# Output steps of an attention stage's last tile sent later, weight splits moved behind transposes, and the ends and starts of the sublayers rebuilt

## Chip, cores and metric

The kernel runs on one core of a Trainium2 chip. The metric is the device time of one launch in microseconds; lower is better. One execution was also recorded by the hardware profiler. The core's engines are TensorE (PE, matrix products and transposes), VectorE (DVE), ScalarE (ACT), GpSimd (POOL) and SyncE (SP, which only issues transfers here).

## What is computed

One step of a two-layer streaming encoder on 1,024 prompt tokens and 8 x 16 sample tokens (1,152 columns in all), model width 1,024, in float32.

```python
for l in range(2):
    h = ada_norm(x, c, ...)                 # RMSNorm * (1 + scale) + shift
    y = even_mixer(h) if l == 0 else odd_mixer(h)   # attention, then @ w_out
    x = x + gate * y
    h = ada_norm(x, c, ...)
    x = x + gate * conv_ffn(h)              # @ w_up, causal conv of width 3, silu(g) * a, @ w_down
y = rmsnorm(x, final_g)
```

The even mixer has four heads of differential attention (A) and eight of sliding-window attention with sinks and rotary embedding (B); the odd mixer has sixteen heads of chunk-band attention with a relative bias (C).

## The kernel before

**Numbers.** Each float32 product is made of three: `mm3` (L84) multiplies high half by high half, high by low, and low by high. Every operand is therefore split: ACT copies it to the high half (`split_high`, L177), DVE subtracts to get the low half (`split_low`, L184). Weights come in chunks of 128 x 1,024 (512 KB) through a ring of raw buffers (`Ring`, L148): SP loads a chunk when the low half of the chunk before it in the same buffer is made.

**Stages.** `encoder` (L2322) runs setup, attention AB, FFN 0, attention C, FFN 1, finish. Each is a block of its own: all engines meet at its end, and no load for the next stage is issued before that. The activations `xT` stay on chip, feature-major, in 8 column blocks of 128 features (called columns below) by 1,152 tokens.

**Start of a sublayer** (`mod_dve` L545, `mod_act` L531, `spread_pe` L523). ACT takes the root of the mean squares (L514). DVE multiplies the sample columns by their gains (L549), then takes the reciprocal (L520) and builds a diagonal (L555); PE spreads it over the partitions (L527, L528); DVE scales columns 0 and 1 (L562), makes the low half of the first weight chunk, then the low half of column 0 (L567), and so on. PE's first product needs the low half of column 0 and of the first chunk.

**Attention** (`attention`, L1139). A tile is a pair of heads (or one differential head): tiles 0 to 3 are A, 4 to 7 B, 8 to 15 C. While a tile's scores, softmax, transposes and values run, PE also makes the q, k, v projections of the next tile. `tile_steps` (L1045) writes the order out: for each unit u of 128 queries scores `S`, values `V`, transposes of the probabilities `T`, outputs `O`, factors `FA`, and between them whole numbers, slots of a certain weight, into which the fill steps `F` (eight k-steps for each third of the tokens) are dealt evenly. All engines walk the same list. In the loop over units there are two slots a unit, `one` between the scores and the transposes, `two` behind the first transposes, the outputs and the factors. When a projection is complete, its weight split `W` is due in the next slot and, for q and k of A and B, the three parts of the rotation `R` in the three slots after that; in the code before `one` and `two` both take due steps:

```python
        one, two = ([0], [0]) if last and u < 3 else ([4], [4])
        ...
        if upto > sent or sent == len(todo):
            steps += due.pop(0)
            due.append([])
```

**The last tile** of a stage fills with the output projection (`P`, 8 chunks, 7 k-steps for each third, L1591) of the seven tiles before it. Those outputs were spilled to memory and are restored (L1365) once the last spill is out, which waits for the low half of tile 6's (14's) last outputs. The slots of units 0 to 2 have weight 0; the first `P` step comes in slot `one` of unit 3 and waits for six of the seven restored tiles. Its k = 7 part, whose input is the last tile itself, is made at the end (L1796): for each of 8 columns nine matmuls, all tokens, into three banks. DVE adds them to `xT` (`residual`, L597: two small operations for the samples, L601 and L603, one for the prompt, L604), ACT squares the column (L483), DVE adds squares together (L494), and PE sums over the features (`sums_pe`, L497: nine matmuls a group, one per 128 tokens).

**Groups of squares.** Attention sums four buffers: columns 0+1+2 after column 5, then 3+4+5, 6 and 7 at the end. The FFN sums three at the end: 0+...+5, 6, 7.

**POOL** exchanges the halves of q and k for the rotation by transfers (L1542), computes a power for each A unit, and issues the cache loads (L1419).

## Time and profile before

| | |
|---|---|
| runs (3) | 3791.2, 3787.69, 3777.33 us; median 3787.69 |
| profiled execution | 3792.35 us, span 3790.8 |
| mean granted clock of PE | 0.948 |
| busy: PE / DVE / ACT / POOL | 3449.8 (91%) / 2121.2 (56%) / 1344.2 (35%) / 479.5 (13%) |
| attention AB, FFN 0, attention C, FFN 1 | about 190 to 1072, to 1944, to 2898, to 3769 |

A timeline row gives start, duration, engine, line, operation, output and inputs, shapes, and in brackets how long the engine stood before it and what ended that. PEclk is the granted clock as a share of 2.4 GHz, so 0.50 is 1.2 GHz. Names with `_AB` belong to the even attention stage, with `_C` to the odd one. A low half's name ends in `l` or `low` (`hl`, `Wl`, `actl`).

### The profile page before, as it was taken

The numbers are of one execution on the slowest core, as the hardware profiler recorded it, in microseconds if no ns is written. First come the engines' busy times: TensorE is split into PE (matmuls) and PEld (weight loads), VectorE is DVE, ScalarE is ACT, GpSimd is POOL, SyncE is SP. The second block draws the span as 40 slices with busy tenths as digits, with TensorE's granted clock in tenths as the row PEclk, the third lists the DMA queues.
The fourth block names the chain that finished last, engine by engine and source line by source line (L and its number), as shares of the span: only waits on it lengthen the run. The fifth ranks groups of instructions, "written<-read, shape, count | busy, mean of one in ns | idle before, by whom it ended". The sixth has DMA issues, their size and how long they took to land. (4 is left out here: it accounts for less than half of the span.)

```text
span 3790.8 us, 54306 instructions
## 1 busy us (share of the span) xinstructions
PE 3449.8 (91%) x20953; PEld 2039.6 (54%) x20953; DVE 2121.2 (56%) x3554; ACT 1344.2 (35%) x2665; POOL 479.5 (13%) x1018
## 2 busy tenths in 40 slices
PE   6978888685989999999989898899798999999998
PEld 3545555453655555555555555555465555555555
DVE  5665555554465555555565555555456555555555
ACT  5744555443232122212234444545332222122221
POOL 1012332221100000000001122222210000000000
PEclk8889999897989999999989999999898999999998
DMA  9723232123111111111022333333521111111111
GB/s 346 267 78 96 68 92 81 54 71 105 37 51 40 40 45 40 44 40 45 29 70 65 114 121 117 125 125 125 182 62 34 46 43 38 49 40 39 40 45 56
DMA packets 222127, 303.87 MB, mean 80 GB/s; under 512 B 24339, under 2 KB 174151, under 8 KB 221314
## 3 DMA queue, kind: packets, MB, share of 16 engines
q1 hardware_dynamic: 191938, 190.39, 15.4%
q0 software_dynamic: 30016, 111.15, 9.6%
q8 instruction: 112, 1.84, 0.2%
q14 instruction: 61, 0.50, 0.0%
HBM read 264.76 MB, written 63.95 MB: 87 GB/s over the span
## 5 line engine op out<-in xcount | busy, mean ns | idle before, releaser
L96 PE MATMUL psum<-h,ffn_high 128*128 128x512 f32 (+1 forms) x2016 | 986.6, 530 | 2.8 <-ACT u L890 2.8
L98 PE MATMUL psum<-hl,ffn_high 128*128 128x512 bf16 (+1 forms) x2016 | 614.7, 338 | 0.0
L100 PE MATMUL psum<-h,ffn_low 128*128 128x512 bf16 (+1 forms) x2016 | 561.6, 332 | 0.0
L96 PE MATMUL psum<-actr,ffn_high 128*128 128x512 f32 (+1 forms) x960 | 472.4, 532 | 7.3 <-DVE xT L604 7.3
L96 PEld LDWEIGHTS psum<-h,ffn_high 128*128 128x128 f32 x2016 | 389.5, 193 | 82.2 <-ACT u L890 3.0
L98 PEld LDWEIGHTS psum<-hl,ffn_high 128*128 128x128 bf16 x2016 | 196.5, 97 | 411.4 <-issue 355.2
L86 PE MATMUL psum<-h,attC_high 128*128 128x384 f32 x744 | 353.5, 475 | 33.0 <-DMA hl<-act_low_dram 14.8
L950 DVE TENSOR_SCALAR y<-u,cvT 128x1168 f32<-128x1168 f32 x88 | 78.1, 888 | 516.1 <-ACT u L895 515.9
L86 PE MATMUL psum<-h,attAB_high 128*128 128x384 f32 x648 | 312.0, 482 | 27.4 <-DMA hl<-act_low_dram 12.8
L98 PE MATMUL psum<-actl,ffn_high 128*128 128x512 bf16 (+1 forms) x960 | 295.2, 341 | 0.0
L182 ACT CAST ffn_high<-ffn_raw 128x1024 fp32r<-128x1024 f32 x130 | 137.2, 1055 | 397.5 <-PE psum L100 388.3
L889 ACT COPY u<-psum 128x1024 f32<-128x1024 f32 x88 | 89.3, 1015 | 517.1 <-PE psum L100 516.4
L100 PE MATMUL psum<-actr,ffn_low 128*128 128x512 bf16 (+1 forms) x960 | 269.6, 335 | 0.0
L87 PE MATMUL psum<-hl,attC_high 128*128 128x384 bf16 x744 | 257.4, 346 | 0.0
L88 PE MATMUL psum<-h,attC_low 128*128 128x384 bf16 x744 | 253.1, 340 | 0.0
L604 DVE SCALAR_TENSOR_TENSOR xT<-psum,mod,xT 128x1024 f32<-128x1024 f32 x192 | 245.3, 1278 | 0.0
L87 PE MATMUL psum<-hl,attAB_high 128*128 128x384 bf16 x648 | 226.9, 350 | 0.0
L88 PE MATMUL psum<-h,attAB_low 128*128 128x384 bf16 x648 | 222.9, 344 | 0.0
L96 PEld LDWEIGHTS psum<-actr,ffn_high 128*128 128x128 f32 x960 | 187.4, 195 | 45.2 <-DVE xT L604 9.8
L736 POOL COPY so<-u 128x2 f32<-128x2 f32 x88 | 18.0, 204 | 1517.6 <-ACT u L890 1517.6
L98 PEld LDWEIGHTS psum<-actl,ffn_high 128*128 128x128 bf16 x960 | 94.2, 98 | 196.3 <-issue 170.0
L86 PEld LDWEIGHTS psum<-h,attC_high 128*128 128x128 f32 x744 | 145.5, 196 | 89.1 <-issue 49.6
(514 smaller groups left out, 7262.3 us busy)
## 6 DMA issues: line engine op xcount, KB each, us to landing
ada_raw<-in_ada_w SPq DMA_DIRECT2D x48, 1024.0 KB, 8.4
ffn_raw<-in_w_up SPq DMA_DIRECT2D x88, 512.0 KB, 3.7
ffn_raw<-in_w_down SPq DMA_DIRECT2D x44, 512.0 KB, 3.5
raw_C<-in_cache_c_k POOLq DMA_DIRECT2D x64, 256.0 KB, 4.3
raw_C<-in_cache_c_v POOLq DMA_DIRECT2D x64, 256.0 KB, 3.4
out_ck_s<-in_cache_c_k POOLq DMA_DIRECT2D x8, 1984.0 KB, 9.0
out_cv_s<-in_cache_c_v POOLq DMA_DIRECT2D x8, 1984.0 KB, 14.5
attC_raw<-in_w_in_odd SPq DMA_DIRECT2D x24, 512.0 KB, 5.3
```

The lines of the kernel that those rows point to most:

```text
L86: pe.matmul(out, w, x, start=start, stop=False, skip_group_check=True)
L87: pe.matmul(out, top(w), xl, start=False, stop=False, skip_group_check=True)
L88: return pe.matmul(out, wl, top(x), start=False, stop=stop, skip_group_check=True)
L96: return pe.matmul(out, w, x[:, lo:hi], start=first and start, stop=last and stop, skip_group_check=True)
L98: return pe.matmul(out, top(w), xl[:, lo:hi], start=first and start, stop=last and stop, skip_group_check=True)
L100: return pe.matmul(out, wl, top(x[:, lo:hi]), start=first and start, stop=last and stop, skip_group_check=True)
L182: act.copy(self.buffers(c)[0][:, :], self.raw[c % self.raws][:, :]).then_inc(self.high[s], 1)
L604: return dve.scalar_tensor_tensor(out=G.xT[:, n, 0:SEQ], in0=y[:, 0:SEQ], scalar=G.mod[:, a, 16 + n, 0:1], in1=G.xT[:, n, 0:SEQ], op0=ALU. ...
L736: pool.tensor_copy(so[:, 2 * g + j, 0:2], U[g][:, SEQ:SEQ + 2])
L889: act.copy(U[gate][:, 2:2 + SEQ], ps[:, 3 * gate:3 * gate + 2, :].rearrange("p b n -> p (b n)"))
L950: ch.then(dve.tensor_scalar(y[:, 0:n], u[:, 2:2 + n], cv[:, l, 2, bass.ds(f, 1)], cv[:, l, 3, bass.ds(f, 1)], ALU.mult, ALU.add))
```

## The change

1. In the last tile the slots of units 0 to 4 (even stage) or 0 to 3 (odd) have weight 0, so that the first output step comes in slot `one` of unit 5 or 4.
2. Slots `one` are of a class `Plain`, and due splits and rotations are never put there, in any tile; they come in slots `two` and in those of the two sample groups.
3. The last chunk's products at the end of attention are made for the samples of all 8 columns first, into two banks, added by two DVE operations; then for the prompt alone, two banks a column.
4. Squares are summed in new groups: attention 0+1 (after column 4), 2+3 (after 6), 4+5, 6+7; FFN 0+1+2+3 (before its last column), 4+5, 6+7.
5. Two raw buffers are shared by all rings. At the end of attention SP loads the first two `w_up` chunks of the FFN, at the end of FFN 0 the q and k chunks of attention C.
6. `mod_dve`: the sample multiplication (L549) and the first low split come behind the diagonal instead of ahead of the reciprocal and behind the first two scalings.

```diff
...
-SQ_AT = {"att": (0, 1, 2, 3, 1, 2, 4, 1), "ffn": (0, 1, 2, 1, 2, 1, 3, 2)}
-SQ_INTO = {"att": {1: 0, 2: 0, 4: 3, 5: 3}, "ffn": {1: 0, 2: 0, 3: 0, 4: 0, 5: 0}}
+SQ_GROUPS = {"att": ((0, 1), (2, 3), (4, 5), (6, 7)), "ffn": ((0, 1, 2, 3), (4, 5), (6, 7))}
+SQ_AT = {"att": (0, 1, 2, 3, 1, 3, 4, 3), "ffn": (0, 1, 2, 3, 1, 2, 3, 2)}
 SQ_BASE = (None, 0, 4, 9, 13)
 LAG = 4
 
 
+def group_head(stage, n):
+
+    return next(g[0] for g in SQ_GROUPS[stage] if n in g)
+
+
 def added(stage, m, n):
 
-    return SQ_BASE[m] + sum(x <= n for x in SQ_INTO[stage])
+    return SQ_BASE[m] + sum(x != group_head(stage, x) for x in range(n + 1))
 
 
...
+    head = group_head(stage, n) if n >= 0 else n
+    if head != n:
+        into = sq[SQ_AT[stage][head]]
         dve.wait_ge(S.sq_ready, KT * (m - 1) + n + 1)
-        if added(stage, m, n) > added(stage, m, 0) + 1:
+        if added(stage, m, n) > SQ_BASE[m] + 1:
             dve.wait_ge(S.sq_added, added(stage, m, n) - 1)
         dve.tensor_tensor(into, into, sq[SQ_AT[stage][n]], ALU.add).then_inc(S.sq_added, 1)
 
 
-def sums_pe(pe, S, G, stage, m, sq, n, first, last):
-
-    if n in SQ_INTO[stage].values() or n == 0:
-        pe.wait_ge(S.sq_added, added(stage, m, max(x for x in SQ_INTO[stage] if SQ_INTO[stage][x] == SQ_AT[stage][n])))
+def sums_pe(pe, S, G, stage, m, sq, g):
+
+    group = SQ_GROUPS[stage][g]
+    first, last = g == 0, g == len(SQ_GROUPS[stage]) - 1
+    if len(group) > 1:
+        pe.wait_ge(S.sq_added, added(stage, m, group[-1]))
     else:
-        pe.wait_ge(S.sq_ready, KT * (m - 1) + n + 1)
+        pe.wait_ge(S.sq_ready, KT * (m - 1) + group[0] + 1)
     for t in range(TB):
-        mm = pe.matmul(G.psum[:, 7, t:t + 1], sq[SQ_AT[stage][n]][:, t * P:(t + 1) * P], G.ones[:, 0:1],
+        mm = pe.matmul(G.psum[:, 7, t:t + 1], sq[SQ_AT[stage][group[0]]][:, t * P:(t + 1) * P], G.ones[:, 0:1],
                        start=(first and t == 0), stop=(last and t == TB - 1), skip_group_check=True)
     if last:
         mm.then_inc(S.sums, 1)
...
-    scaled_s = ch.mark(dve.tensor_tensor(t4, x4, G.gs[:, m, :, 1:NC9].unsqueeze(3).broadcast_to([P, KT, NB, NS]), ALU.mult))
     if m:
         rstd_dve(dve, S, G, m)
     dve.wait_ge(S.rstd9, m + 1)
@@ -554,6 +562,8 @@
     for lo, hi in ((0, 4), (4, TB)):
         dve.tensor_tensor(d3[:, lo:hi, :], ident.unsqueeze(1).broadcast_to([P, hi - lo, P]),
                           G.rstd9[:, lo:hi].unsqueeze(2).broadcast_to([P, hi - lo, P]), ALU.mult).then_inc(S.diag, 1)
+    scaled_s = ch.mark(dve.tensor_tensor(t4, x4, G.gs[:, m, :, 1:NC9].unsqueeze(3).broadcast_to([P, KT, NB, NS]), ALU.mult))
+    ring.split_low(dve, c)
     dve.wait_ge(S.root, m + 1)
 
     def scaled(k):
@@ -570,7 +580,6 @@
 
     scaled(0)
     scaled(1)
-    ring.split_low(dve, c)
     low(0)
     ring.split_low(dve, c + 1)
     scaled(2)
...
+def first_up(ins, x):
+
+    l, gate = x // 2, x % 2
+    return ins["w_up"][l].rearrange("(k p) n -> p k n", p=P)[:, :, gate * HALO:gate * HALO + P]
+
+
+def first_odd(ins, x):
+
+    return ins["w_in_odd"][0].rearrange("(k p) n -> p k n", p=P)[:, :, x * D:x * D + P]
+
+
+def rows_by_k(raw):
+
+    return raw[:, :].rearrange("p (k n) -> p k n", k=KT)
+
+
...
             def body(i):
                 c, t = chunks(i)
-                up(i, c, t, 0, 0)
+                early = isinstance(i, int) and i == 0
+                if not early:
+                    up(i, c, t, 0, 0)
                 c += 1
                 if not isinstance(i, int):
                     down(i - 1, c, t, 0)
                     down(i - 1, c + 1, t, 1)
                     c += 2
-                up(i, c, t, 0, 1)
+                if not early:
+                    up(i, c, t, 0, 1)
                 up(i, c + 1, t, 1, 0)
                 up(i, c + 2, t, 1, 1)
 
@@ -702,6 +730,12 @@
                 down(i, c, 0, 0)
                 down(i, c + 1, 0, 1)
                 c += 2
+            if l == 0:
+                for x in range(2):
+                    j = (AB_CHUNKS + x) % 2
+                    c = fb + FCH - 3 + j
+                    sp.wait_ge(ring.low[c % 3], c // 3 + 1)
+                    sp.dma_start(rows_by_k(G.raws[j]), first_odd(ins, x)).then_inc(S.t_landed[j], 16)
 
...
+                    if is_last(i) and n == 6:
+                        pe.wait_ge(S.st_evac, NG * (l + 1))
+                        sums_pe(pe, S, G, "ffn", m + 1, sq, 0)
 
...
-            pe.wait_ge(S.st_evac, NG * (l + 1))
-            for n in (0, 6, 7):
-                sums_pe(pe, S, G, "ffn", m + 1, sq, n, n == 0, n == 7)
+            for g in (1, 2):
+                sums_pe(pe, S, G, "ffn", m + 1, sq, g)
 
...
+            squares_dve(dve, S, "ffn", m + 1, sq, KT - 1)
 
 
...
+class Plain(int):
+
+    pass
 
 
...
-        one, two = ([0], [0]) if last and u < 3 else ([4], [4])
+        one, two = ([Plain(0)], [0]) if last and u < (5 if kind == "B" else 4) else ([Plain(4)], [4])
...
-        if upto > sent or sent == len(todo):
+        if not isinstance(s, Plain) and (upto > sent or sent == len(todo)):
             steps += due.pop(0)
             due.append([])
...
-        ring = Ring(nc, ctx, f"att{kinds}", 2, S.t_landed, S.t_high, S.t_low, S.t_used)
+        ring = Ring(nc, ctx, f"att{kinds}", 2, S.t_landed, S.t_high, S.t_low, S.t_used, shared=G.raws)
...
+                    if odd and T == T0 - 1 and s[1] != "v":
+                        return
...
+            for x in range(2):
+                sl, n = ring.at(next(c for c in (cb + total - 2, cb + total - 1) if c % 2 == x))
+                sp.wait_ge(ring.low[sl], n + 1)
+                sp.dma_start(rows_by_k(G.raws[x]), first_up(ins, 2 * odd + x)).then_inc(S.f_landed[x], 16)
 
...
-                        pe.wait_ge(S.out_evac, 4 * KT * odd + i - 1)
+                        pe.wait_ge(S.out_evac, (4 * KT + 1) * odd + i - 1)
...
             for n in range(KT):
-                pe.wait_ge(S.out_evac, 4 * KT * odd + 3 * KT + max(0, n - 1))
-                mm = mm9(pe, ps, 3 * (n % 2), w[:, n * P:(n + 1) * P], wl[:, n * P:(n + 1) * P],
-                         h[:, 7, :], hl[:, 7, :], True, True)
+                mm = mm3(pe, ps[:, 4 + n // 4, n % 4 * P:(n % 4 + 1) * P], w[:, n * P:(n + 1) * P], wl[:, n * P:(n + 1) * P],
+                         h[:, 7, SEQ:TOK], hl[:, 7, SEQ:TOK], n % 4 == 0, n % 4 == 3)
+            mm.then_inc(S.out_ready, 1)
+            for n in range(KT):
+                if n != 1:
+                    pe.wait_ge(S.out_evac, (4 * KT + 1) * odd + 3 * KT + n)
+                for b in range(2):
+                    lo, hi = COLS[b]
+                    mm = mm3(pe, ps[:, 2 * (n % 2) + b, :], w[:, n * P:(n + 1) * P], wl[:, n * P:(n + 1) * P],
+                             h[:, 7, lo:hi], hl[:, 7, lo:hi], True, True)
                 mm.then_inc(*((S.out_ready, 1) if n < KT - 1 else (S.t_used[(cb + total - 1) % 2], 1)))
-                if n == 5:
-                    sums_pe(pe, S, G, "att", m + 1, sq, 0, True, False)
-            for n in (3, 6, 7):
-                sums_pe(pe, S, G, "att", m + 1, sq, n, False, n == 7)
+                if n in (4, 6):
+                    sums_pe(pe, S, G, "att", m + 1, sq, n // 2 - 2)
+            for g in (2, 3):
+                sums_pe(pe, S, G, "att", m + 1, sq, g)
 
 
         @block.scalar
...
+            dve.wait_ge(S.out_ready, 3 * KT * odd + 2 * KT + 1)
+            gated = tail.rearrange("p (n b q) -> p n b q", n=KT, b=NB)
+            ch.then(dve.tensor_tensor(gated, ps[:, 4:6, :].rearrange("p x (n b q) -> p (x n) b q", n=4, b=NB),
+                                      G.mod[:, a, 16:24, 1:NC9].unsqueeze(3).broadcast_to([P, KT, NB, NS]), ALU.mult))
+            x = G.xT[:, :, SEQ:TOK]
+            dve.tensor_tensor(x, x, tail.rearrange("p (n t) -> p n t", n=KT), ALU.add).then_inc(S.out_evac, 1)
             for n in range(KT):
                 if n < KT - 1:
-                    dve.wait_ge(S.out_ready, (3 * KT - 1) * odd + 2 * KT + n + 1)
+                    dve.wait_ge(S.out_ready, 3 * KT * odd + 2 * KT + 1 + n + 1)
                 else:
                     ring.done(dve, cb + total - 1)
-                residual(dve, ch, S, G, n, a, 3 * (n % 2), rtmp[:, n % 2, :]).then_inc(S.out_evac, 1)
+                x = G.xT[:, n, 0:SEQ]
+                dve.scalar_tensor_tensor(out=x, in0=ps[:, 2 * (n % 2):2 * (n % 2) + 2, :].rearrange("p b n -> p (b n)"),
+                                         scalar=G.mod[:, a, 16 + n, 0:1], in1=x, op0=ALU.mult,
+                                         op1=ALU.add).then_inc(S.out_evac, 1)
                 squares_dve(dve, S, "att", m + 1, sq, n - 1)
+            squares_dve(dve, S, "att", m + 1, sq, KT - 1)
...
+        G.raws = [sb(f"raws{j}", [P, D]) for j in range(2)]
         G.h = sb("h", [P, KT, TOK], F32R)
         G.hl = sb("hl", [P, KT, TOK], BF16)
         attention(nc, S, G, ins, outs, "AB")
```

## Rows read from the trace of the kernel before

**Rows 1.** PE's timeline, last tile of each attention stage: start, us, instruction, idle before.

```profile
932.21 0.66 PE L86 MATMUL psum<-h,attAB_high 128*128 128x384 f32 x1 [12.78 <-DMA hl<-act_low_dram]
...
2731.68 0.66 PE L86 MATMUL psum<-h,attC_high 128*128 128x384 f32 x1 [14.84 <-DMA hl<-act_low_dram]
...
2740.47 0.48 PE L86 MATMUL psum<-h,attC_high 128*128 128x384 f32 x1
...
2740.99 0.48 PE L86 MATMUL psum<-h,attC_high 128*128 128x384 f32 x1
```

**Rows 2.** Table of waits of PE: us in total, times, longest.

```profile
PE psum L1660 <- DVE Wl_C L2034: 13.9, 8, 2.0
```

**Rows 3.** ACT's timeline, third tile of the odd stage.

```profile
2239.01 1.03 ACT L182 CAST attC_high<-attC_raw 128x1024 fp32r<-128x1024 f32 x1
...
2239.94 1.06 ACT L1893 CAST W_C<-psum 128x512 fp32r<-128x512 f32 x2
...
2248.76 1.07 ACT L1893 CAST W_C<-psum 128x512 fp32r<-128x512 f32 x2 [1.20 <-PE psum L1660]
```

**Rows 4.** DVE's timeline, the same place.

```profile
2240.07 1.23 DVE L188 TENSOR_TENSOR attC_low<-attC_raw,attC_high 128x1024 bf16<-128x1024 f32 x1 [1.99 <-ACT attC_high L182]
...
2241.21 1.28 DVE L2034 TENSOR_TENSOR Wl_C<-psum,W_C 128x512 bf16<-128x512 f32 x2
```

**Rows 5.** Windows: length, busy us (count) of PE, PEld, DVE, ACT, POOL; PEclk, DMA share, GB/s.

```profile
2240.00:2242.00 2.00, 0.08 (x1) 0.00 (x0) 1.93 (x3) 1.42 (x5) 0.00 (x0) 1.00 0.00 0
2244.00:2246.00 2.00, 2.00 (x9) 0.90 (x6) 1.97 (x5) 0.53 (x1) 0.00 (x0) 0.50 0.18 54
```

**Rows 6.** PE's timeline, second tile of the even stage.

```profile
400.65 0.30 PE L86 MATMUL psum<-v_AB,W_AB 128*128 128x128 f32 x1 [1.66 <-DVE actl_AB L2059]
```

**Rows 7.** DVE's timeline, end of the even attention stage and start of its FFN.

```profile
1060.50 0.28 DVE L601 TENSOR_TENSOR E_AB<-psum,mod 128x128 f32<-128x128 f32 x1
...
1061.03 1.28 DVE L604 SCALAR_TENSOR_TENSOR xT<-psum,mod,xT 128x1024 f32<-128x1024 f32 x1
...
1071.74 1.23 DVE L549 TENSOR_TENSOR y<-xT,gs 128x1024 f32<-128x1024 f32 x1 [9.43 <-PEq L1141]
```

**Rows 8.** PE's timeline, ends of attention and FFN, start of the FFN.

```profile
1053.37 2.06 PE L504 MATMUL psum<-ones,f_q_AB 128*128 128x1 f32 x18
...
1067.43 3.98 PE L504 MATMUL psum<-ones,f_k_AB 128*128 128x1 f32 x18
...
1083.06 0.77 PE L86 MATMUL psum<-h,ffn_high 128*128 128x512 f32 x1 [4.99 <-DVE hl L567]
...
1935.43 7.79 PE L504 MATMUL psum<-ones,y 128*128 128x1 f32 x36
```

**Rows 9.** ACT's timeline, the same end and start.

```profile
1062.34 1.16 ACT L483 ACTIVATE f_k_AB<-xT 128x1152 f32<-128x1152 f32 x1 [1.82 <-DVE xT L604]
...
1071.71 0.27 ACT L514 ACTIVATE root<-psum,columns 128x9 f32<-128x9 f32 x1 [6.70 <-PEq L1141]
```

**Rows 10.** ACT's timeline, exponentials in the last tiles.

```profile
917.73 0.51 ACT L1948 ACTIVATE E_AB<-E_AB,st_AB 128x256 f32<-128x256 f32 x1 [1.81 <-DVE st_AB L2128]
...
922.49 0.51 ACT L1948 ACTIVATE E_AB<-E_AB,st_AB 128x256 f32<-128x256 f32 x1 [2.39 <-DVE st_AB L2128]
...
951.81 0.51 ACT L1948 ACTIVATE E_AB<-E_AB,st_AB 128x256 f32<-128x256 f32 x1 [3.31 <-DVE st_AB L2128]
...
960.43 0.51 ACT L1948 ACTIVATE E_AB<-E_AB,st_AB 128x256 f32<-128x256 f32 x1 [3.24 <-DVE st_AB L2128]
...
2745.15 0.83 ACT L1948 ACTIVATE E_C<-E_C,st_C 128x640 f32<-128x640 f32 x1 [4.32 <-DVE st_C L2128]
...
2755.44 0.83 ACT L1948 ACTIVATE E_C<-E_C,st_C 128x640 f32<-128x640 f32 x1 [4.33 <-DVE st_C L2128]
```

**Rows 11.** DVE's timeline, tile 5 of the even stage.

```profile
805.90 0.58 DVE L2064 TENSOR_TENSOR actl_AB<-psum,actr_AB 64x128 bf16<-64x128 f32 x2
```

**Rows 12.** POOL's timeline, tile 5 of the even stage.

```profile
813.85 1.99 POOL L1542 DMA_DIRECT2D sw_AB<-f_k_AB  x4 [2.27 <-ACT f_k_AB L1846]
```

More of the change, by code:

```diff
@@ L148, with __init__ @@
 class Ring:
-    def __init__(self, nc, ctx, tag, size, landed, high, low, used, n=1024, raws=None, first=0):
+    def __init__(self, nc, ctx, tag, size, landed, high, low, used, n=1024, raws=None, first=0, shared=()):
         self.size, self.landed, self.high, self.low, self.used = size, landed, high, low, used
         self.raws, self.first = raws or size, first
-        self.raw = [ctx.enter_context(nc.sbuf_tensor(f"{tag}_raw{s}", [P, n], F32)) for s in range(self.raws)]
+        self.raw = list(shared) + [ctx.enter_context(nc.sbuf_tensor(f"{tag}_raw{s}", [P, n], F32))
+                                   for s in range(len(shared), self.raws)]
         self.w = [ctx.enter_context(nc.sbuf_tensor(f"{tag}_high{s}", [P, n], F32R)) for s in range(size)]
@@ L619, in sb @@
             return ctx.enter_context(nc.sbuf_tensor(f"{name}{l}", shape, dt))
[L621 removed]
+        ring = Ring(nc, ctx, f"ffn{l}", 3, S.f_landed, S.f_high, S.f_low, S.f_used, first=FBASE // 3, shared=G.raws)
         actr, actl = sb("actr", [P, 2, TOK], F32R), sb("actl", [P, 2, TOK], BF16)
@@ L1178, in attention @@
         sq = [F["q"][:, :], F["k"][:, :], F["v"][:, :], E[:, 0:TOK], sw[:, :]]
+        tail = E[:, 1280:2304] if odd else E[:, 2048:3072]
         a = m
@@ L1989, in final @@
             def final(n):
-                act.wait_ge(S.out_evac, 4 * KT * odd + 3 * KT + n + 1)
+                act.wait_ge(S.out_evac, (4 * KT + 1) * odd + 3 * KT + 1 + n + 1)
             squares_act(act, S, G, "att", m + 1, sq, final)
@@ L2176, in out_third @@
                 else:
-                    dve.wait_ge(S.out_ready, (3 * KT - 1) * odd + 2 * n + b + 1)
+                    dve.wait_ge(S.out_ready, 3 * KT * odd + 2 * n + b + 1)
                 upto = min(hi, SEQ)
```

3 lines of the change are left out of this document (removed).

## The prediction

> **What bounds the kernel now.** The page's table of busy time comes first: TensorE (PE) is busy for nine tenths of the span and no other engine for much over half, so only time in which PE stands still, or runs at the lower of its two clock levels, can be won. The table of waits of PE and the timelines say where that is. Four kinds of places matter for this change.
>
> (1) The start of the output projection in the last tile of each attention stage. PE stands 12.78 us and 14.84 us there until the rows that were spilled to memory have landed [rows 1]. Those are its longest waits. Its queue is in order, so attention work that is ready behind the first output step waits too.
>
> (2) The middle tiles of the odd stage. Seven times PE waits nearly 2 us for a low half of the probabilities before the third piece of transposes of unit 4 (8 waits of this kind, 13.9 us together, 2.0 the longest) [rows 2]. ScalarE (ACT) has a 1.03 us weight split just ahead of the copy of the probabilities [rows 3], VectorE (DVE) its 1.23 us half of the same split just ahead of their low half [rows 4]. PE does 0.08 us of work in 2 us, and two microseconds later its granted clock is 0.50, that is 1.2 GHz instead of 2.4 [rows 5]. The even stage's A tiles show the same split as a wait of 1.66 us [rows 6].
>
> (3) The end of each sublayer: residual adds on DVE [rows 7], then column sums of squares on PE. A group of nine sums takes 2.06 us at the full clock and 3.98 at the lower one [rows 8].
>
> (4) The start of the next sublayer, a pure chain: root on ACT [rows 9], DVE with a multiplication of the sample columns ahead of the reciprocal [rows 7], spread on PE, scaling, high half, low half, and only then PE's first product [rows 8].
>
> **Part 1, output steps later.** The last tile of the even stage now sends its first output step behind the scores of unit 5 instead of unit 3, that of the odd stage behind unit 4. The landing does not move: the spill waits for the same low half, and the transfers fill the queues. So what is won is the attention work that PE can do while it stood. Without output steps a unit of the even tile comes every 4.8 us (917.73 to 922.49), so two more fit into 12.78 us and PE still waits some 3 us. With them a unit takes 8.62 us (951.81 to 960.43) [rows 10]; 13 output steps of three products, 0.52 us each (2740.47 to 2740.99) [rows 1], are 6.8 of that. A unit's own work is 1.8 to 2.0 us, two units **4.0 us**. In the odd tile a full unit takes 10.29 us [rows 10], less 6.8 is 3.5; unit 4 has one piece of transposes and two blocks of values less, I take **2.8 us**. The same output steps are spread over fewer slots; the total does not change and PE is full there. Bounds for the two: 4 us (a unit at the low clock takes longer than I think) and 10 us (denser filling also closes some later waits).
>
> **Part 2, splits and rotations behind the transposes.** Only a weight split that came between scores and transposes moves: one in each of the 12 tiles that fill q, k and v, and in five of them the three parts of q's rotation, which also go to every second slot. In the odd tile the copy of the probabilities could start at 2239.01 instead of 2239.94, and its low half some 0.6 us later instead of at 2241.21: 1.6 us sooner, which leaves about 0.4 of PE's wait. The split is not gone, it now stands on DVE between the normalisation of unit 5 and the low half of the third piece; PE will find itself waiting there, for 1.2 to 1.3 us, at the values of unit 4, and the maxima of unit 6 come only 0.4 us sooner. But the copy that waited 1.20 us for PE's transposes (2248.76) [rows 3] no longer does, since PE comes there at full clock. 0.4 + 1.2 = 1.6 us for a tile. Seven tiles make 11.2; I take **10.6 us**, as the clock need not fall behind each of these waits. Bounds: 0.4 us each (3 us), and wait and clock in full, some 3.6 each (25 us).
>
> That the lost clock counts is read from the rows: the product after the wait runs at 0.50. The Trainium skill ("TensorE: Matmul & The Clock Gate", Part 1: The HAM clock gate) advises to leave the ramp out of a model, as under 1% of a typical span. By that rule this term would be 0.4 us a tile and the total some 29 us instead of 37; the same page (HAM oscillation) prices a throttled stretch at half its length, which is nearer to what I do.
>
> In the four A tiles with a full fill the 1.66 us wait [rows 6] has the same cause; the split then stands where the first part of the rotation stood, and this goes where the third did. I take 1.5 each, **6.0 us**; bounds 0 and 4 each, since the clock is low behind some of them. Tile 5 gives **1.0**. The delayed rotation is needed only by the copy of q in the second group and by the exchange of k's rows; its cover is shown below.
>
> **Part 3, ends of attention.** Before, the last residual starts at 1061.03 [rows 7], its square ends at 1063.5 [rows 9], the sums at 1067.43 + 3.98 = 1071.41 [rows 8]. Now each of 8 columns costs DVE 1.2 us instead of 1.2 + 0.53 (1060.50 to 1061.03), 4.2 less, against two operations on all sample columns, 1.25 each by the nearest row (L549, 1.23) [rows 7]. That is 1.7 us sooner, but one more group of sums (2.06) stands before PE's last column. I take the last residual to end at 1061.5, 0.8 sooner. Behind it: square 1.16, an addition that is new on this path (1.3, as a residual of like size), one group of sums at the low clock 3.98 and some 0.3 of signals, to 1068.2: 3.2 to 3.4 us less, **6.8 us** for two stages. Bounds 1 each (the columns give nothing) and 5.3 each (the last sums at full clock).
>
> **Part 4, ends of the FFN.** Three groups behind the last column were 2.06 + 7.79 us [rows 8]. Now one (2.06) comes before the last column, which thus ends that much later, and behind it stand residual 1.8, square 1.2, addition 1.35, one cold group 3.9 and signals: 10.3 instead of 9.9. The second group is hidden under the residual. **-0.4** each, **-0.8 us**; bounds -1.5 and +1.9 each.
>
> **Part 5, starts.** The root ends at 1071.98 [rows 9], the reciprocal follows L549, which ends at 1072.9 [rows 7]: 0.8 us won, and L549 fits into DVE's wait for the spread. The first low split (1.23) [rows 4] goes there too, as its weights landed in the stage before; it stood between scaling and the first low half, on which PE waits at 1083.06 [rows 8]. 2.0 us for each of three stages. DVE is ahead of PE by little afterwards, so the shift lasts. In the first stage the weights cannot be early; between 0 and 2.0 I take 0.6. **6.6 us.** The six early loads cost SP nothing that anyone waits for: they are the last entries of its queue, behind the last splits of the stage, when the transfers are idle.
>
> **Sum:** 4.0 + 2.8 + 10.6 + 6.0 + 1.0 + 6.8 - 0.8 + 6.6 = 37.0 us. The profiled execution took 3792.35 (span 3790.8), so 3755.4 for it; it stands 4.7 above the median of the runs, 3787.69, so **3750.7, forecast 3751 us**. 0.5% (19 us) is about what can be told from no change.
>
> **Rivals.**
> (a) The gap that the split opens behind unit 5 takes the clock down as the old one did. For it: 0.4 and 1.3 us of standing within 5 us. Against it: single waits of 1.2 us later in the same tiles are followed by full clock. Then the odd tiles give 0.4 each: 29 us or less, 3760. Chance 0.20. (The page's advice on the ramp would lead to the same time.)
> (b) The clock comes back wherever a wait goes, in the A tiles too: near the upper bounds, 45 to 55 us, 3738. Chance 0.12.
> (c) The ends and the splits only trade places with other waits (ACT's and DVE's chain is as long as PE's work): part 1 and part 5 stay, under 19 us, 3772. Chance 0.08.
> (d) Slower: the rotation. Its third part frees the buffer into which GpSimd (POOL) exchanges k's rows. It will now run behind the output step at 805.90 [rows 11], to about 808; POOL starts the exchange at 813.85, when ACT has evacuated k [rows 12]. There are 6 us of slack. From there on each microsecond holds POOL's queue, with the cache loads behind it, and PE. To eat 37 us and 19 more over five tiles it would have to be 17 us late in each: 3807. Chance 0.03.
> (e) The early weights do not land before the boundary, since the load waits for the last split: three starts give 0.8 each, 3755. Chance 0.02.
> Forecast: 0.55.
>
> **The numbers.** Faster by over 0.5% are the forecast, (a), (b) and (e): 0.89; within it (c): 0.08; slower (d): 0.03. The range takes in (a) and the better half of (b), and half of the bounds of part 2: 3730 to 3768.
>
> **What would show it.** In the profile after: the waits for the landing down to about 3 and 9 us; the waits before the third transposes gone from PE's table and shorter ones before the values of unit 4; granted clock 1.0 in the odd tiles; two groups of sums between the last columns; PE's first product 11.4 us after the root reduced to 9.4. It would be wrong if PE's work between the landing and the end of the last tile grew, if the low-clock stretches stayed, or if DVE or POOL waited for exchanges.

## The result, and the profile after

| | before | changed |
|---|---|---|
| first measurement, median | 3787.20 us (4 runs) | 3748.97 us (4 runs, 3739.40 to 3764.63) |
| ratio, 95% interval | | 0.9906, 0.9877 to 0.9935 |
| second measurement, median | 3786.37 us (24 runs) | 3752.80 us (6 runs, 3740.80 to 3761.02) |
| ratio, 95% interval | | 0.9910, 0.9887 to 0.9934 |
| profiled execution: time, span, clock | 3792.35, 3790.8, 0.948 | 3764.63, 3763.1, 0.949 |

The forecast was 3751 us. The changed kernel's profiled execution is the slowest of its first four, 16 us above their median; why that is turned out to be the main thing to learn here.

**What came as read.** PE's timeline of the last tiles (columns as in [rows 1]); the waits of 12.78 and 14.84 us are these now, where about 3 and 9 were expected:

```profile
921.72 0.66 PE L86 MATMUL psum<-h,attAB_high 128*128 128x384 f32 x1 [1.75 <-DMA hl<-act_low_dram]
...
2715.75 0.66 PE L86 MATMUL psum<-h,attC_high 128*128 128x384 f32 x1 [11.67 <-DMA hl<-act_low_dram]
```

PE's table of waits (us in total, times, longest). What was 13.9 us in 8 waits at the third transposes [rows 2] is 4.0 in 14, and the values of the probabilities (L116) have 22.8 us in 22 waits where they had 17.0 in 15:

```profile
PE psum L116 <- DVE Wl_C L2089: 22.8, 22, 1.3
PE psum L1708 <- DVE Wl_C L2089: 4.0, 14, 0.4
```

In one odd tile (units 4 and 5, PE's timeline) the 1.96 us wait of [rows 5]'s place has become the two that were forecast, 0.36 and, for the values of unit 4, 0.83 where 1.2 to 1.3 was expected:

```profile
2215.57 0.41 PE L1708 MATMUL psum<-consts,E_C 128*128 128x128 f32 x2 [0.36 <-DVE Wl_C L2089]
2219.41 0.38 PE L116 MATMUL psum<-W_C,v_C 128*128 128x256 f32 x1 [0.83 <-DVE Wl_C L2089]
```

The end of even attention and the start of its FFN answer to [rows 8]. Two groups of sums, 1038.16 and 1042.91, stand ahead of the last column's products now; the third, 1046.29, runs right behind them, and PE waits 2.06 us for the last addition; the root follows at 1054.43, and PE's first product comes 9.47 us behind it instead of 11.35. The end of FFN 0 has one group behind the last addition (1922.07, 4.00 us), where the row of before had 7.79 us of groups:

```profile
1038.16 2.06 PE L513 MATMUL psum<-ones,f_q_AB 128*128 128x1 f32 x18
...
1042.91 2.06 PE L513 MATMUL psum<-ones,f_v_AB 128*128 128x1 f32 x18
...
1046.29 2.06 PE L513 MATMUL psum<-ones,f_k_AB 128*128 128x1 f32 x18
1050.42 3.71 PE L513 MATMUL psum<-ones,sw_AB 128*128 128x1 f32 x18 [2.06 <-DVE sw_AB L501]
...
1063.90 0.77 PE L86 MATMUL psum<-h,ffn_high 128*128 128x512 f32 x1 [3.97 <-DVE hl L577]
...
1922.07 4.00 PE L513 MATMUL psum<-ones,y 128*128 128x1 f32 x18 [2.59 <-DVE y L501]
```

The k exchange of tile 5 starts behind ACT's copy of k with the same 2.27 us wait as before [rows 12]; the delayed rotation holds up nobody:

```profile
805.10 2.00 POOL L1590 DMA_DIRECT2D sw_AB<-f_k_AB  x4 [2.27 <-ACT f_k_AB L1901]
```

**What did not.** Here are the seven odd tiles with a full fill, each from its first exponential to the next tile's. The windows give length, busy us (and count) of PE, PEld, DVE, ACT and POOL, then PEclk, DMA share, GB/s; changed kernel first:

```profile
1985.69:2082.93 97.24, 86.94 (x629) 57.84 (x630) 56.91 (x131) 48.92 (x111) 23.50 (x43) 1.00 0.35 107
2082.93:2185.49 102.56, 93.70 (x637) 62.04 (x635) 56.92 (x131) 48.93 (x111) 23.59 (x43) 0.93 0.39 124
2185.49:2288.11 102.62, 93.47 (x634) 61.75 (x632) 56.90 (x131) 48.92 (x111) 23.52 (x43) 0.93 0.37 115
2288.11:2390.89 102.78, 93.38 (x633) 61.73 (x632) 56.94 (x131) 48.93 (x112) 23.51 (x43) 0.93 0.37 115
2390.89:2493.94 103.05, 93.41 (x632) 61.83 (x632) 56.92 (x131) 48.92 (x111) 23.55 (x43) 0.93 0.37 114
2493.94:2591.20 97.26, 86.96 (x630) 57.87 (x631) 56.89 (x131) 48.93 (x112) 23.54 (x43) 1.00 0.37 113
2591.20:2688.46 97.26, 87.35 (x634) 58.08 (x633) 56.90 (x131) 48.92 (x111) 23.53 (x43) 1.00 0.38 121
```

Kernel before, second and third of these tiles:

```profile
2112.61:2210.36 97.75, 86.72 (x630) 57.82 (x630) 56.88 (x131) 48.82 (x111) 23.55 (x43) 1.00 0.36 111
2210.36:2309.38 99.02, 88.57 (x634) 58.72 (x633) 56.87 (x131) 48.92 (x111) 23.49 (x43) 0.98 0.38 119
```

The same work takes 97.3 us where the clock is granted throughout and 102.6 to 103.1 where its mean is 0.93. Before, it took 99.0 at 0.98 in nearly every tile. The odd tiles of this execution are thus slower than before by 3.6 us in sum (699.2 to 702.8), where 10.6 less was forecast. The 0.93 is one stretch at about half clock near the tile's end. It begins right behind two waits of PE that the tiles at 1.00 have too, to the hundredth. PE's timeline, a tile at 0.93 and then one at 1.00:

```profile
2167.14 0.77 PE L1703 MATMUL psum<-consts,E_C 128*128 128x128 f32 x5 [1.05 <-DVE E_C L2223]
2169.54 0.33 PE L86 MATMUL psum<-W_C,v_C 128*128 128x128 f32 x1 [1.11 <-DVE Wl_C L2089]
...
2578.14 0.77 PE L1703 MATMUL psum<-consts,E_C 128*128 128x128 f32 x5 [1.05 <-DVE E_C L2223]
2580.54 0.33 PE L86 MATMUL psum<-W_C,v_C 128*128 128x128 f32 x1 [1.11 <-DVE Wl_C L2089]
```

And windows of 14 us from there (columns as above):

```profile
2171.00:2185.00 14.00, 14.00 (x80) 9.90 (x80) 4.65 (x7) 4.13 (x7) 0.00 (x0) 0.54 0.79 278
...
2578.00:2592.00 14.00, 11.75 (x113) 9.09 (x113) 8.27 (x15) 7.16 (x15) 2.58 (x5) 1.00 0.89 296
```

Equal waits, different clock. Low-clock stretches that stay were one of the prediction's own signs of being wrong, and here they stayed. So the result could not be read as the sum of its parts from one execution, and the experiments were timed in many.

### The profile page after: what moved, and what is told of

Read it like the earlier page. It is cut to its first block and busy times, and to the rows that moved or that the text cites. A ratio compares the mean times of both kernels' runs of the same rounds, so it can differ in the third digit from the quotient of the medians.

```text
span 3763.1 us, 54278 instructions
## 1 busy us (share of the span) xinstructions
PE 3452.9 (92%) x20953; PEld 2039.0 (54%) x20953; DVE 2119.7 (56%) x3526; ACT 1344.5 (36%) x2665; POOL 482.1 (13%) x1018
## 3 DMA queue, kind: packets, MB, share of 16 engines
q1 hardware_dynamic: 191938, 190.39, 15.6%
## 5 line engine op out<-in xcount | busy, mean ns | idle before, releaser
L86 PE MATMUL psum<-h,attC_high 128*128 128x384 f32 (+1 forms) x768 | 366.7, 478 | 31.3 <-DMA hl<-act_low_dram 11.7
L86 PE MATMUL psum<-h,attAB_high 128*128 128x384 f32 (+2 forms) x672 | 323.0, 481 | 19.6 <-DVE hl L577 8.7
L87 PE MATMUL psum<-hl,attC_high 128*128 128x384 bf16 (+1 forms) x768 | 267.7, 349 | 0.0
L88 PE MATMUL psum<-h,attC_low 128*128 128x384 bf16 (+1 forms) x768 | 263.7, 343 | 0.0
L87 PE MATMUL psum<-hl,attAB_high 128*128 128x384 bf16 (+2 forms) x672 | 235.8, 351 | 0.0
L88 PE MATMUL psum<-h,attAB_low 128*128 128x384 bf16 (+2 forms) x672 | 232.1, 345 | 0.0
L613 DVE SCALAR_TENSOR_TENSOR xT<-psum,mod,xT 128x1024 f32<-128x1024 f32 x176 | 224.8, 1277 | 0.0
L183 ACT CAST ffn_high<-ffn_raw 128x1024 fp32r<-128x1024 f32 x42 | 44.2, 1052 | 379.9 <-PE psum L100 379.9
```

Of the source, the lines that this page charges most:

```text
L86: pe.matmul(out, w, x, start=start, stop=False, skip_group_check=True)
L87: pe.matmul(out, top(w), xl, start=False, stop=False, skip_group_check=True)
L88: return pe.matmul(out, wl, top(x), start=False, stop=stop, skip_group_check=True)
L183: act.copy(self.buffers(c)[0][:, :], self.raw[c % self.raws][:, :]).then_inc(self.high[s], 1)
L613: return dve.scalar_tensor_tensor(out=G.xT[:, n, 0:SEQ], in0=y[:, 0:SEQ], scalar=G.mod[:, a, 16 + n, 0:1], in1=G.xT[:, n, 0:SEQ], op0=ALU. ...
```

## The experiments

Ten runs, each profiled once and timed beside the kernel before. Times are medians; a ratio, with its 95% interval, is against the kernel before. The changed kernel was timed beside the first four only; the kernel before has medians of 3786.37, 3789.10 and 3787.23 us in the three measurements, so a difference between kernels of two measurements is uncertain by about 3 us.

### The changed kernel again

No edit.

> The changed kernel once more, unchanged. In its first profile (span 3763.1 us) four tiles of the odd stage took 102.6 to 103.1 us at a mean granted clock of 0.93 and two took 97.3 us at 1.00, with the same list of PE's waits in both. Theory A (a tile's waits decide its clock): the same tiles are at 0.93 again, and the profile is again some 15 us above the median. Theory B (where the tile stands in time when its waits come decides, so the clock differs from execution to execution with equal waits): other tiles, or none, are at 0.93, each tile takes about 97.3, 99 or 102.6 us, and the executions spread over 25 us (3739 to 3765), their times following the mean clock at some 3.8 us for each 0.001, while span times mean clock stays at 3571 to 3577 us.

Measured: 3752.80 us; span 3751.1 at clock 0.953 in the profile. Two of the seven odd tiles are at 0.93 (102.8 and 103.1), five take 97.2: theory B. Six executions range from 3740.80 (clock 0.955) to 3761.02 (0.951). Span times mean clock is 3576 us here, the mean over executions, and 3593 for the 24 executions of the kernel before. By this product 17 us of the 34 won are less standing and the other half is clock (mean 0.9535 instead of 0.9492). The division is rough: the product counts a slow stretch at half its length, and slow work hides waits. A tile of 102.78 us with 13.7 us at half clock comes to 95.9, one of 97.26 us at full clock to 97.3.

### Parts 1 and 2 alone, part 2 undone

```diff
 # part 2 alone
-one, two = ([0], [0]) if last and u < 3 else ([4], [4])
+one, two = ([Plain(0)], [0]) if last and u < 3 else ([Plain(4)], [4])
-if upto > sent or sent == len(todo):
+if not isinstance(s, Plain) and (upto > sent or sent == len(todo)):
 # part 1 alone
-one, two = ([0], [0]) if last and u < 3 else ([4], [4])
+one, two = ([0], [0]) if last and u < (5 if kind == "B" else 4) else ([4], [4])
 # part 2 undone, from the changed kernel
-one, two = ([Plain(0)], [0]) if last and u < (5 if kind == "B" else 4) else ([Plain(4)], [4])
+one, two = ([0], [0]) if last and u < (5 if kind == "B" else 4) else ([4], [4])
-if not isinstance(s, Plain) and (upto > sent or sent == len(todo)):
+if upto > sent or sent == len(todo):
```

> The kernel before with part 2 alone: splits and rotations never between scores and transposes. The prediction's theory: 17.6 us less (10.6 in the odd tiles, 6.0 in the A tiles, 1.0 in tile 5), 3770 us, with odd tiles of 97.4 us. Theory B: what the waits give is 0.5 us for each odd tile (97.75 to 97.26 us where both were at clock 1.00) and 1 to 2 for each A tile, some 8 us together by span times mean clock (3594 to 3586); the rest, from -25 to +10 us, is clock that comes or goes between executions, so the median may be anywhere from 3762 to 3790.

Measured: 3781.25 us, 5.1 us less by the medians; ratio 0.9977 (0.9960 to 0.9995), which is 8.7 us less. Five executions lie at 3763 to 3771 and seven at 3781 to 3788. The profile is of one of the five (3764.18) and shows one tile of 103.1 and six of 97.3: by the tiles a lucky execution. Span times mean clock is 3587, as theory B had it (3586), and 17.6 us less is outside the interval.

> The kernel before with part 1 alone: output steps of the last tile from unit 5 or 4 on. The prediction's theory: 6.8 us less, 3780 us; the waits for the landing 3 and 9 us. The first profile of the changed kernel shows 1.75 and 11.67 us: if the even stage's tile then gives 5 us and the odd one's 3, 8 us less. Rival: the wait only moves into other waits of the last tile, and less than 2 us is won.

Measured: 3776.83 us, ratio 0.9975 (0.9960 to 0.9990), 9.5 us less. The waits for the landing are 0.94 and 9.97 us. From its first exponential to the root, the last tile takes 152.8 us in the even stage (160.1 and 159.5 in the two profiles without part 1) and 187.1 in the odd one (192.3 and 192.8): 7.0 and 5.4 us less, each from one or two profiles. The wait did not move into others.

> The changed kernel with part 2 undone: splits and rotations again in any slot. The prediction's theory: 17.6 us slower than the changed kernel, 3767 us. Theory B: 8 us slower by span times mean clock (3573 to 3581), and in time between 15 us faster and 30 us slower, most likely 8 to 15 us slower.

Measured: 3765.43 us, ratio 0.9946 (0.9927 to 0.9966): 12.6 us slower than the changed kernel's 3752.80 in the same measurement. The odd tiles are back at 99.0 and 0.98, six of seven; the first takes 97.7. Span times mean clock is 3583, near theory B's 3581.

Part 2 is thus worth 5 us (added to the kernel before) and 13 us (taken from the changed one) by the medians, 9 and 14 by the ratios. The odd tiles of the profiles of all kernels, but for those with the more-fill edit below: with the splits moved (seven profiles, 49 tiles) 36 take 97.2 to 97.3 us and 13 take 102.6 to 103.1; with the splits where they were (three profiles, 21 tiles) 16 take 99.0, three 97.7 to 97.8 and two over 106. Seven tiles add up to 691 us on average with the split moved and to 697 without. That difference is not clear of the scatter: with the split moved the sum ranges from 680.8 to 702.8 us, without from 691.8 to 700.8. And 5 of the 6 us are the first tile's, which is over 106 us in two of the three old profiles; the other six tiles together differ by 0.9 us.

Those two first tiles also show that the stretch is not new. In the kernel before it follows the waits of 1.05 and 1.12 us of the first tile (a window, columns as above):

```profile
2095.90:2109.50 13.60, 13.38 (x77) 9.39 (x77) 4.63 (x7) 3.55 (x6) 0.25 (x1) 0.50 0.87 302
```

### Sums of squares behind the last column

```diff
-                    if is_last(i) and n == 6:                  # FFN
-                        pe.wait_ge(S.st_evac, NG * (l + 1))
-                        sums_pe(pe, S, G, "ffn", m + 1, sq, 0)
...
-            for g in (1, 2):
+            pe.wait_ge(S.st_evac, NG * (l + 1))
+            for g in (0, 1, 2):
...
-                if n in (4, 6):                                # attention
-                    sums_pe(pe, S, G, "att", m + 1, sq, n // 2 - 2)
-            for g in (2, 3):
+                if n == 4:
+                    sums_pe(pe, S, G, "att", m + 1, sq, 0)
+            for g in (1, 2, 3):
```

> The changed kernel with the sums of squares moved: in the FFN all three groups behind the last column, in attention the group 2+3 too (only 0+1 stays in front). Theory: the group of 2.06 us ahead of the last column is what made the FFN stages 2 us longer than before (859.4 to 861.2 us from first product to root, where 0.4 was predicted), and ate most of part 3's gain; PE stands idle behind the last column anyway (2.06 us at 1050.42). Then each FFN end is 2 us sooner and each attention end 0.8 to 2 us (DVE's queue limits it), 6 to 8 us in all, 3745 us where the changed kernel has 3752. Rival: behind the last column the groups queue up at the low clock (3.98 us each) and the last one starts no sooner: within 2 us of the changed kernel, or slower.

Measured: 3743.30 us, ratio 0.9889 (0.9869 to 0.9909). By the medians that is 9.5 us less than the changed kernel, where 6 to 8 were expected. Both FFN stages take 857.6 us from first product to root; the changed kernel's two profiles have 859.8 to 862.5, the profiles with the old grouping 859.4 on average. In PE's timeline two groups run while DVE and ACT finish the last column, and the last group starts 0.58 us after them:

```profile
1913.19 4.07 PE L513 MATMUL psum<-ones,u 128*128 128x1 f32 x36
1917.84 4.00 PE L513 MATMUL psum<-ones,y 128*128 128x1 f32 x18 [0.58 <-DVE y L501]
```

The theory holds for the FFN. The attention ends give less: the last tiles take 151.7 and 182.9 us where the changed kernel has 152.0 and 184.0 on average.

### More fill in the sample groups

```diff
-                 ("SK", g, 2), x, ("SK", g, 3), ("VH", g, 0), ("VH", g, 1), ("X", u), 9 * x, ("FA", u), ("VI", g, 0),
+                 ("SK", g, 2), x, ("SK", g, 3), ("VH", g, 0), ("VH", g, 1), ("X", u), 11 * x, ("FA", u), ("VI", g, 0),
-                 ("VI", g, 1)] + ([("QZ", 1)] if g == 0 else []) + [("T", u, 0), 2 * x] + \
+                 ("VI", g, 1)] + ([("QZ", 1)] if g == 0 else []) + [("T", u, 0), 4 * x] + \
...
-[4 * late, ("N", QB + 1), 4 * late, ("O", QB + 1)]
+[3 * late, ("N", QB + 1), 3 * late, ("O", QB + 1)]
```

> The changed kernel with more fill steps where PE still waits in the two sample groups of a tile: ahead of their last transposes (11 parts instead of 9) and ahead of their values (4 instead of 2), one part less at two places at the tile's end. PE waits there 1.05 and 0.59 or 1.11 us in each group, and the 13.7 us at 1.2 GHz of the slow odd tiles begin right behind the second pair. Theory B (these waits, when they come at the wrong moment, take the clock down): the waits shrink to under 0.5 us each, no odd tile is at 0.93 any more, all of them take 94.5 to 97 us, and the kernel is 10 to 25 us faster than the changed one. Rival C: every other slot gets some 5% less fill, so as much waiting opens there, and the 0.93 tiles stay or come at other places: within 5 us of the changed kernel or slower.

Measured: 3737.20 us (3734.06 to 3738.82), ratio 0.9869 (0.9848 to 0.9891), 15.6 us below the changed kernel's 3752.80, within the 10 to 25 us of theory B. The waits, PE's timeline of one tile (1.05, 0.59, 1.05 and 1.11 before; the third is gone):

```profile
2431.07 0.77 PE L1703 MATMUL psum<-consts,E_C 128*128 128x128 f32 x5 [0.52 <-DVE E_C L2223]
2433.48 0.33 PE L86 MATMUL psum<-W_C,v_C 128*128 128x128 f32 x1 [0.59 <-DVE Wl_C L2089]
...
2452.28 0.33 PE L86 MATMUL psum<-W_C,v_C 128*128 128x128 f32 x1 [0.59 <-DVE Wl_C L2089]
```

Windows of two of its odd tiles:

```profile
2171.50:2268.40 96.90, 87.50 (x635) 58.13 (x634) 56.94 (x133) 49.05 (x111) 23.54 (x43) 1.00 0.39 122
2268.40:2365.30 96.90, 87.49 (x634) 58.13 (x633) 56.97 (x133) 49.05 (x111) 23.54 (x43) 1.00 0.39 120
```

A tile at full clock is only 0.4 us shorter than the changed kernel's, so rival C is right in that as much standing opened elsewhere (a wait of 1.4 us came at the third transposes). Span times mean clock is even higher, 3582 against 3576. But no tile is at 0.93, and the five executions lie within 5 us: that part of theory B holds. Low stretches did not end altogether: in one tile of 97.6 us the new wait of 1.4 us is followed by 3.3 us at 0.50. The last tile of the odd stage, which has the same lists, lost 3 us (187.2).

### The start's order back, and weights not early

```diff
 # start_order_back
+    scaled_s = ch.mark(dve.tensor_tensor(t4, x4, ...))     # ahead of the reciprocal again
     if m:
         rstd_dve(dve, S, G, m)
...
-    scaled_s = ch.mark(dve.tensor_tensor(t4, x4, ...))
-    ring.split_low(dve, c)
...
     scaled(1)
+    ring.split_low(dve, c)
 # weights_not_early: the two loads of each stage leave the end of the stage before
+            for x in range(2):                               # start of the FFN's SP block
+                sp.dma_start(rows_by_k(G.raws[x]), first_up(ins, 2 * l + x)).then_inc(S.f_landed[x], 16)
```

> The changed kernel with the order of the sublayer's start as before (sample multiplication ahead of the reciprocal, first low half behind two scalings), the weights still loaded early. Prediction's theory: of the 2.0 us that each start gained, all comes from these two moves (0.8 and 1.2): root to first product 11.4 us again at three starts, 6 us slower, some 3758 us. Rival: the early weights alone give part of it, and the starts take 10 to 10.6 us.

Measured: 3753.02 us, ratio 0.9914 (0.9887 to 0.9941), so no difference in time that could be told from the changed kernel. Its profile has all seven odd tiles at 97.3, which hides the loss in that execution; span times mean clock, 3581 against 3576 over all executions, agrees with 6 us of standing. The three starts read 11.34, 11.34 and 11.35 us from root to first product, where the changed kernel has 9.47, 9.29 and 9.22 (and 9.47, 8.89, 8.92 in its second profile): the two moves give all of it, and the early weights nothing without them.

> The changed kernel with the first two weight chunks of the FFNs and of the odd stage loaded at their stage's start again, everything else as it is. The high half of the first chunk was made 3.9 us behind the root in the kernel before and takes 1.0; the low half then ends 6.2 us behind the root, where the changed kernel needs DVE for the first scaling at 5.55. Prediction's theory (early weights are what allows the low half to move forward): root to first product 10 to 10.2 us instead of 9.2 to 9.5, 2 us slower in all. Rival: the second chunk's landing (5.9 us behind the root) holds ACT and DVE too, and the start is back at 11.3 us.

Measured: 3751.75 us, ratio 0.9904 (0.9878 to 0.9930); the starts take 10.14, 10.05 and 10.16 us. The early weights are worth 0.6 to 0.9 us at each start, as the first expectation had it. ACT waits for the landing, and DVE's low half ends 6.3 us behind the root of 1052.09:

```profile
1056.09 1.04 ACT L183 CAST ffn_high<-raws 128x1024 fp32r<-128x1024 f32 x1 [3.74 <-DMA raws<-in_w_up]
...
1057.17 1.22 DVE L189 TENSOR_TENSOR ffn_low<-raws,ffn_high 128x1024 bf16<-128x1024 f32 x1 [1.97 <-ACT ffn_high L183]
```

### The odd stage's output steps later still

```diff
-one, two = ([Plain(0)], [0]) if last and u < (5 if kind == "B" else 4) else ([Plain(4)], [4])
+one, two = ([Plain(0)], [0]) if last and u < (5 if kind == "B" else 6) else ([Plain(4)], [4])
```

> The changed kernel with the odd stage's first output step in unit 6 instead of 4 (the even stage as it is). Of 11.7 and 10.9 us that PE still waits for the landing there, two units of its own work fill some 7: the wait goes to 4, and at 2.7 us a unit (the odd tile gained 5.4 us by one unit, more than its wait shrank) the kernel is 5 to 7 us faster than the changed one, 3746 us. Rival: with only three units left to take 168 output steps, the steps stand together where nothing covers the chain of the last units, and half or all of it is given back: 0 to 3 us.

Measured: 3744.45 us, ratio 0.9894 (0.9872 to 0.9917). By the median that is 8 us less than the changed kernel, but the stage says 1.7: the odd last tile takes 182.3 us instead of 184.0. The long wait for the landing is gone, and the units that PE now does there have waits of their own (PE's timeline):

```profile
2689.93 0.35 PE L116 MATMUL psum<-W_C,v_C 128*128 128x256 f32 x1 [1.79 <-DVE hl L2119]
...
2701.32 0.66 PE L1708 MATMUL psum<-consts,E_C 128*128 128x128 f32 x2 [2.67 <-DVE Wl_C L2089]
```

The rival comes closer. Where the rest of the median's difference comes from is not shown: the mean clock is 0.9542 instead of 0.9535, span times mean clock 3573 instead of 3576, and the ratio's interval overlaps the changed kernel's.

### Together

The sums, the later output steps and the extra fill in one kernel, the fill not in the last tile:

```diff
     late = 0 if fill == "q" else 1
+    more = 0 if fill == "q" or last else 1
...
-("X", u), 9 * x
+("X", u), 9 * x + 2 * more
-[("T", u, 0), 2 * x]
+[("T", u, 0), 2 * x + 2 * more]
-[4 * late, ("N", QB + 1), 4 * late, ("O", QB + 1)]
+[4 * late - more, ("N", QB + 1), 4 * late - more, ("O", QB + 1)]
```

> The changed kernel with what the last runs won put together: sums of squares behind the last columns, more fill in the sample groups (not in the last tile, where it made the odd stage's last tile 3 us longer), the odd stage's first output step in unit 6. By the stages: sums 1 to 3.5 us at each of four ends (8 to 9 us), more fill 15 us, later output 2 us: 3726 us, with all odd tiles near 96.9 us and the executions within 6 us of each other. Rival: the gains meet at the same clock stretches and 3732 to 3738 us are left.

Measured: 3732.27 us (3731.53 to 3732.82), ratio 0.9857 (0.9834 to 0.9881): 17 and 21 us faster than the changed kernel by its two medians, 55 than the one before. The sum of the single gains (3726) was not reached; the rival's 3732 to 3738 is what came. Its odd tiles take 96.8 to 97.6 and one 99.7, with 6.8 us at 0.50 in it. The FFN stages take 857.7 and 859.2 us, so the second did not keep its whole gain. The four executions lie within 1.3 us of each other.

## Why the prediction was right, and where its steps were not

The total, 37.0 us, is right: 33.6 to 38.2 by the medians. That is in part luck: the terms are not all right, and their errors cancel. Part 1 gave more than forecast, by the stages (12.4) even more than its upper bound of 10 us, and the odd tiles of part 2, parts 3 and 4 gave less. The measured column compares stages of profiles that differ in one part (part 4: fourteen FFN stages with the new groups and six with the old ones). The rows rest on few profiles; by the scatter between these I estimate them good to a microsecond or two, those of part 2 to two to four.

| term | predicted | measured | from |
|---|---|---|---|
| 1, even tile | 4.0 | 7.0 | last tile with part 1 alone against without |
| 1, odd tile | 2.8 | 5.4 | the same |
| 2, odd tiles | 10.6 | 6, not clear of the scatter | seven tiles, 697 to 691 on average |
| 2, A tiles | 6.0 | 7.7 | four tiles, 426.3 to 418.6 on average |
| 2, tile 5 | 1.0 | 0.8 | 80.7 to 79.9 |
| 3, ends of attention | 6.8 | 3.9 | last tiles, 0.8 and 3.1 behind part 1's gain |
| 4, ends of the FFN | -0.8 | -2.8 | first product to root, 859.4 to 860.8 on average, twice |
| 5, starts | 6.6 | 5.7 | 11.2 to 9.3 us on average, three starts |
| sum | 37.0 | 33.7 | |

**Part 1** was undersized. "The landing does not move" held in the odd stage (25.8 to 27.7 us behind the tile's first exponential wherever PE waits for it), not in the even one, where it ranges from 18.3 to 21.3. There 5.0 of the 7.0 us lie behind the landing (139.5 to 134.5), near the 4.0. In the odd tile the price of a unit was at fault: its first full unit (10.29) was taken, and 0.7 us taken off; the next two last 10.9 and 11.7 (2755.4 to 2766.3 to 2778.0), and less the same 6.8 us of output steps the three average 4.2. That the gain is more than that was not traced further; denser fill had been named as a reason for the upper bound. The twelve executions with part 1 alone are 9.5 us faster, less than the 12.4 of the two stages in its one profile.

**Part 2, odd tiles**: the waits went as worked out (1.96 to 0.36, a new one of 0.83), and so did the small gain without the clock: 97.75 to 97.26 is 0.5 us where both are at full clock, "0.4 us each". The step that failed is "as the clock need not fall behind each of these waits": 0.6 us was kept back for it over all seven tiles, where the shortfall is 0.7 us for each. The wait that was closed took the clock down by a little (99.0 less 97.75, 1.3 us, nearly every tile). With it closed, a pair of waits at the tile's end that had taken the clock down in the first tile only (2 of 21 old tiles) is followed by the long stretch (5.5 us) in a quarter of the tiles (13 of 49). That closing the one brought out the other is the reading that fits; no run shows it apart from where in time the tiles stand. Rival (a) put that loss behind unit 5 and at 1.2 us a tile; its place and its size were wrong, its kind was right.

On what a low stretch costs, the windows say: 13.7 us of it (2171 to 2185 and the ends of its neighbours, summed as twice the missing clock) lengthen a tile by 5.3 to 5.8 us, 0.4 of the stretch. The Trainium skill ("TensorE: Matmul & The Clock Gate", HAM oscillation) prices it at half. Here PE stands in part of the stretch at full clock (busy 11.75 of 14 us), and the slower work fills these waits (14.00 of 14). The same page says (Part 1: The HAM clock gate) that the number of slow matmuls at a kernel's start varies from run to run of the same kernel. The two profiles of the changed kernel show such a variation in mid-kernel, with four and two slow tiles. Of that start it also says that a model can leave it out as under 1% of a span. The executions here differ by that much (3740 to 3765 us is 0.7%), but the change's whole gain is 0.9%, up to half of it clock, so the advice does not carry over to comparing two kernels this close.

**Part 3** was oversized in two places. From the last residual to the root the row of before has 10.68 us (1061.03 to 1071.71); with part 1 alone, with the same code there, it is 9.71 (1054.91 to 1064.62). Six such ends take 9.65 to 9.73 three times and 10.6 to 11.2 three times, so 10.68 was no lasting price. The changed kernel has 7.94 there, as worked out (8.0). And the columns, from which 0.8 us was expected at each end, gave 0.1 on average against part 1 alone (0.9 later in the even stage, 1.1 sooner in the odd). The group of sums ahead of the last column, which the prediction saw, delays that column by 0.9 us, as moving it back showed: DVE's last residual starts 3.84 us behind the row of the two before it, instead of 4.75.

**Part 4** took a duration from one execution too, and failed by it more plainly. "Three groups behind the last column were 2.06 + 7.79 us" is one execution's clock. The same products in another (part 1 alone, PE's timeline):

```profile
1926.31 2.14 PE L504 MATMUL psum<-ones,u 128*128 128x1 f32 x18
1928.31 5.90 PE L504 MATMUL psum<-ones,y 128*128 128x1 f32 x36
```

The groups of the old end were 1.9 us cheaper than taken. Moving a group ahead of the last column then costs 1.4 us a stage. This part of the change is a loss, and putting it behind the column wins it back with 1.8 more.

**Part 5** is right: 1.9 us at each of three starts. Of the 2.0, 1.2 to 1.3 come from the order with late weights and 0.6 to 0.9 from their being early. The 0.6 us of the first stage can't be seen: its root to first product scatters from 22.2 to 24.9 us.

Of the other rivals, (b) would need the clock back everywhere, and the tiles at 0.93 speak against it; only the more-fill kernels come to its time (3732 to 3739), by waits closed elsewhere. (c) is excluded by the time, (e) by the starts, which gave 1.9 us and not 0.8. (d) is excluded by POOL's unchanged 2.27 us.

Left open: what decides whether a given pair of waits takes the clock down. It was not tried to move the start of the odd stage by a known time with everything else equal. None of 14 tiles with the second pair mostly closed was at 0.93 against 13 of 49 with it open; neighbouring tiles of one execution are not independent, and the added fill changed waits in other places too, so this supports the cause rather than proves it. The spread of the executions supports it as well: 5 and 1.3 us, against 11 to 25 in the kernels with the split moved and the pair open (four to twelve executions each).

## What to carry to other kernels

Where PE is busy for nine tenths, price a wait twice: as standing, and as the clock that it may take down. The second can hang on several short waits close together, and where one wait is closed, look what the next ones do. Look for such pairs along the whole repeated tile and fill them together; here that won 15 us more. And take a duration at an idle edge (sums, ends of stages) from more than one execution, since the row of one may hold the lower clock. Where the engine that is late is not the one with the work, small work on the bound engine belongs behind the last product, where it stands anyway, not ahead of it.

## What the runs showed of the hardware that was not expected

The granted clock makes two kinds of the same tile: 97.3 us at 1.00 and 102.6 to 103.1 at 0.93, and none of the 49 with the split moved lies between. Four tiles in a row fell one way and the fifth the other, with equal waits of 1.05 and 1.11 us. The executions of a kernel with such a pair of waits spread over 11 to 25 us; with it closed, over 1.3 to 5 us. Span times mean clock scatters less in the changed kernel, 3571 to 3579 us over its ten executions, where the times scatter from 3739 to 3765. It is no clean measure of work and standing: in the kernel with part 2 alone it goes from 3578 to 3596, the slowest executions having the lowest, and with more fill it is 6 us higher while the time is 15 us lower.
